# Moving the forget gates' elementwise arithmetic from VectorE to GpSimd in a hybrid attention encoder layer

## The chip, the cores and the metric

The kernel runs on one core of a Trainium2 chip. The metric is the device time of one execution in microseconds (us). The engines are TensorE (PE: matmuls, and PEld for its weight loads), VectorE (DVE), ScalarE (ACT), GpSimd (POOL) and SyncE (SP, which here only issues DMAs).

## What is computed

One layer of a streaming encoder for 512 prompt tokens and 64 sample tokens, 576 in all. The model width is 2048, with 16 heads of sliding-window attention (group A) and 16 heads of forgetting attention (group B). The part that the change touches is the forget gate: one number per token and group-B head.

```
z = h @ w_in                                    # queries, keys, values of A and B, and fz (16 columns)
logf = log_sigmoid(fz + b_f)
F = cumsum(logf)                                # over tokens; the sample continues the cache's sum
logit[t, s] (group B) += F[t] - F[s]
h = LN1(alpha*h + concat(oA, oB) @ w_o)
h = LN2(alpha*h + relu(h @ w_up)^2 @ w_down)
h = h + sigmoid(h @ w_pg + b_pg) * (p @ w_pe)
```

## The kernel before

Activations lie with features on the partitions and the 576 tokens along the free axis. Every large product is written as three matmuls, because each operand is split into a rounded high part and a low part (hi*hi, hi*lo, lo*hi). ACT makes the high part of a weight unit (`w_hi`, line 1141 is its copy helper) and DVE makes the low part by a subtraction (`w_lo`, line 1650). PE then runs "tiles" of 16 steps `c`, six matmuls of 288 columns in each step (line 633).

Attention is woven into these tiles. While PE makes the query tile of head pair q, it also does the attention of an earlier pair: at each step `c` one slot of `attend`. A slot has a score product (lines 885, 886, and 904, 905 for the sample's), the maximum on DVE (1773), the exponential on ACT (1217), a reciprocal and a normalisation on DVE (1778, 1781), a transposition on PE (938, 942), its copy-out on ACT, and the product with the values (960). The scores have two banks, so the score of slot j waits until the exponential of slot j-2 is done. The slots of a pair run from step 15 of one tile to step 12 of the next, and the first score of each pair lies about one tile after the first score of the pair before. Between its slots DVE also rotates the next pair's queries (1835, 1838, 1843) and makes their low parts (`query_lows`, 1819). GpSimd copies the high query halves to the other operand tensor (`second_queries`, cast at line 2397): PE's first score of a pair waits for both low parts and for both copies of that pair (semaphores `op_dve` and `second_ready`).

The forget gates are computed in rows of a 16-partition scratch area, `f_tmp`, which is laid over the accumulator `acc`, so the trace names its tile `acc`. The numerically careful log-sigmoid needs min, add, max, a reciprocal, three products, a comparison, an addition and a subtraction. Then three running sums (`tensor_tensor_scan`) give F. ACT rounds F to a high part (`F_HI`), and the low part and the two negated parts follow over 1088 columns. In the kernel before, DVE does all of this in `gates(k)`: step k = 16*att + c, so k = 18 to 31 lies among the attention slots of pair 0 and k = 32 to 44 among those of pair 1. The three engines' orders are written out by hand and each engine runs its instructions strictly in order; `chain` is a semaphore by which DVE waits for its own earlier results.

When the rows are complete (`f_rows` at 4), GpSimd issues 13 DMAs of them to DRAM (lines 2402 to 2406); the group-B attention reads them back about 115 us later.

The stretch in question has four pairs. Below, pair n's stretch runs from its first score to the next pair's first score. Weight units, attention and rotation are the same in each of them, and the gates lie in the stretches of pairs 0 and 1, with a tail at the start of pair 2's.

Of the kernel before, what the change touches and what calls it, by code (L numbers as in the profile page):

```python
# [13 lines left out]
TOK = PROMPT + SAMPLE  # L14
# [100 lines left out]
F_X, F_M, F_E, F_W, F_L, F_D, F_R, F_G = (TOK * k for k in range(2, 10))  # L115
F_SUM = F_G + TOK
F_ALL = TOK + PAST
F_HI = F_X
F_LO = F_HI + F_ALL
F_NHI = F_LO + F_ALL  # L120
F_NLO = F_SUM + F_ALL
F_C = F_NLO + F_ALL
F_ONE = F_C + PAST
# [121 lines left out]
def build(nc, t):  # L245

    f32, f32r = mybir.dt.float32, mybir.dt.float32r
    ACT, ALU = mybir.ActivationFunctionType, mybir.AluOpType
    AX = mybir.AxisListType.X
    outer = ExitStack()  # L250
    with outer:
# [3 lines left out]
        def sem(name):  # L255
            return outer.enter_context(nc.semaphore(name))
# [165 lines left out]
        def tile_ps(n):  # L422
# [32 lines left out]
        f_exp, f_arg, f_log, f_w, f_sum, f_hi, f_rows, f_saved = (sem(n) for n in (  # L455
            "f_exp", "f_arg", "f_log", "f_w", "f_sum", "f_hi", "f_rows", "f_saved"))
# [103 lines left out]
        f_tmp = acc[0:16, :, :].rearrange("p k t -> p (k t)")  # L560
# [1083 lines left out]
        def _(dve):  # L1644
            chain = Chain(dve, ch_dve)
            V = nc.vector
# [200 lines left out]
            def row(col, n=TOK):  # L1847
                return f_tmp[:, col:col + n]

            def rounded(col):  # L1850
                return f_tmp.bitcast(f32r)[:, col:col + F_ALL]
            def query_lows(att, i=None, dp=0):
                lows([(sq1[64:128, 0, 0:TOK], rot[0:64, :], sq1[0:64, 0, 0:TOK], SCALE),
                      (sq1[0:64, 1, 0:TOK], rot[64:128, :], sq1[64:128, 1, 0:TOK], SCALE)], OP_KV + 2 * att, i, 2 * dp)
# [20 lines left out]

            def gates(k):

                if k == 18:
                    chain.add(V.tensor_scalar(row(F_M), row(F_D), 0.0, None, ALU.min))
                if k == 19:  # L1880
                    chain.wait()
                    dve.wait_ge(f_w, 1)
                    chain.add(V.tensor_scalar(row(F_D), row(F_W), -1.0, None, ALU.add))
                if k == 20:
                    chain.wait()
                    chain.add(V.tensor_scalar(row(F_R), row(F_D), 2.0 ** -23, None, ALU.max))
                quarter = {21: 0, 23: 1, 24: 2, 25: 3}.get(k)
                if quarter == 0:
                    chain.wait()
                if quarter is not None:  # L1890
                    part = row(F_R + TOK // 4 * quarter, TOK // 4)
                    chain.add(V.reciprocal(part, part))
                if k == 26:
                    chain.wait()
                    chain.add(V.tensor_tensor(row(F_R), row(F_R), row(F_E), ALU.mult))
                if k == 28:
                    chain.wait()
                    dve.wait_ge(f_log, 1)
                    chain.add(V.tensor_tensor(row(F_L), row(F_L), row(F_R), ALU.mult))
                if k == 30:  # L1900
                    chain.add(V.scalar_tensor_tensor(row(F_D), row(F_D), 0.0, row(F_E), ALU.is_equal, ALU.mult))
                if k == 31:
                    chain.wait()
                    chain.add(V.tensor_tensor(row(F_L), row(F_L), row(F_D), ALU.add))
                if k == 33:
                    chain.wait()
                    chain.add(V.tensor_tensor(row(F_G), row(F_M), row(F_L), ALU.subtract))
                if k == 34:
                    chain.add(V.memset(row(F_X), 0.0))
                    chain.wait()  # L1910
                    dve.wait_ge(clogf_landed, 16)
                    chain.add(V.tensor_tensor_scan(row(F_SUM, PROMPT), row(F_X, PROMPT), row(F_G, PROMPT), 0.0, ALU.add, ALU.add))
                if k == 36:
                    chain.add(V.tensor_tensor_scan(row(F_SUM + TOK, PAST), row(F_X, PAST), row(F_C, PAST), 0.0, ALU.add, ALU.add))
                    chain.wait()
                    last = F_SUM + TOK + PAST - 1
                    V.tensor_tensor_scan(row(F_SUM + PROMPT, SAMPLE), row(F_X, SAMPLE), row(F_G + PROMPT, SAMPLE),
                                         row(last, 1), ALU.add, ALU.add).then_inc(f_sum, 1)
                if k == 41:
                    dve.wait_ge(f_hi, 1)  # L1920
                    V.tensor_tensor(rounded(F_LO), row(F_SUM, F_ALL), row(F_HI, F_ALL), ALU.subtract).then_inc(f_rows, 1)
                if k == 42:
                    V.tensor_scalar(rounded(F_NHI), row(F_HI, F_ALL), -1.0, None, ALU.mult).then_inc(f_rows, 1)
                if k == 44:
                    dve.wait_ge(f_rows, 2)
                    V.tensor_scalar(rounded(F_NLO), row(F_LO, F_ALL), -1.0, None, ALU.mult).then_inc(f_rows, 1)
                    V.memset(row(F_ONE), 1.0).then_inc(f_rows, 1)


            def swa_part(c, att, i=None, dp=0):  # L1930
# [11 lines left out]
            def swa_pair(q, att, i=None, dp=0):  # L1942
                split_at = SPLIT_AT if att else FIRST_SPLIT_AT
                for c in range(KT):
                    swa_part(c, att, i, dp)
                    if c in split_at:
                        ahead.upto(U_QA + 2 * q + split_at.index(c) + 2, i, 2 * dp)
                    if i is None:
                        gates(KT * att + c)
# [247 lines left out]
            def operands_lo(v):  # L2197

                dve.wait_ge(f_hi_done, v + 1)
                if v >= LATE:  # L2200
                    for (first, n, hi), (_, _, lo) in zip(late_staging(v, 0), late_staging(v, 1)):
                        ins = V.tensor_tensor(lo, f_blk[:, 1 + first:1 + first + n, :], hi, ALU.subtract)  # L2202
                    ins.then_inc(f_ready, 1)
                    return
                if v == 0:
                    V.tensor_tensor(f_blk_r[:, 1:8, :], f_blk[:, 1:8, :], stage_r[:, :, :], ALU.subtract).then_inc(f_ready, 1)
                    return
                V.tensor_tensor(staging(x_lo), f_blk[:, 1:8, :], staging(x_hi), ALU.subtract).then_inc(f_ready, 1)
# [125 lines left out]
        def _(pool):  # L2334
            P = nc.gpsimd
# [57 lines left out]
            def second_queries(pair):  # L2393

                for k, rows in enumerate((slice(0, 64), slice(64, 128))):
                    pool.wait_ge(op_act, OP_KV + 2 * pair + k + 1)
                    P.tensor_copy(sq2[rows, k, :], sq1[rows, k, 0:TOK]).then_inc(second_ready, 1)

            for pair in range(3):
                second_queries(pair)  # L2400
            pool.wait_ge(f_rows, 4)
            pool.dma_start(t["logf"], f_row(F_G, TOK)).then_inc(f_saved, 16)
            for k, (q, kk_, cc_) in enumerate(((F_HI, F_ONE, F_ONE), (F_LO, F_ONE, F_ONE), (F_ONE, F_NHI, F_NHI), (F_ONE, F_NLO, F_NLO))):
# [265 lines left out]
```

## Time and profile before

| | us |
|---|---|
| median of 3 runs | 2564.83 |
| lowest, highest | 2564.14, 2566.44 |
| the profiled execution | 2565.85 |
| its span, first to last instruction | 2564.3 |
| PE busy, DVE busy, ACT busy, POOL busy | 2521.9, 1779.8, 1129.6, 250.5 |

The profile is of one execution. Busy times of one engine can be compared with the length of a stretch; idle time of an engine that is not the bottleneck costs nothing. A name such as `acc<-acc` is the tensor written and the tensors read; an instruction on 16x576 works on 16 partitions and 576 elements in each. In a list of instructions in order of time a line may stand for several equal ones (x2), and the brackets name the idle time before it and what ended it.

### The profile page before, as it was taken

The page shows a single profiled execution, that of the slowest core. Times are in us where ns is not written, and L with a number is a line of the kernel's source. Part 1 is how long each engine was busy: PE and PEld are TensorE (multiplying, and loading weights), DVE is VectorE, ACT ScalarE, POOL GpSimd, SP SyncE. Part 2 cuts the span into 40 slices and gives each one's busy share as a digit, 9 for nine tenths or more (in the row PEclk, how much of TensorE's full clock was granted, in tenths as well). Part 3 has the DMA queues.
Part 4 walks back from the last instruction along what each step waited for, and adds up shares of the span by engine and source line. Part 5 has one row for each costly group of instructions (what it writes and reads, how often), then busy time and mean ns, then how long its engine had stood idle before and what let it go on. Part 6 is the DMA issues. An engine that isn't in the chain of part 4 may idle for free.

```text
span 2564.3 us, 47672 instructions
## 1 busy us (share of the span) xinstructions
PE 2521.9 (98%) x19265; PEld 2486.0 (97%) x19265; DVE 1779.8 (69%) x2316; ACT 1129.6 (44%) x1667; POOL 250.5 (10%) x377
## 2 busy tenths in 40 slices
PE   8999999999999999999999999999999999999998
PEld 7889999999999999999999999999999999999998
DVE  8887444445444888888888887888888888887522
ACT  5566444445322555555555555333333333335321
POOL 2121221122000001000000001100000000000000
PEclk9999999999999999999999999999999999999999
DMA  6321222222322345555555557986456646323331
GB/s 209 108 58 56 93 86 93 84 87 88 133 83 83 110 161 213 196 183 184 189 196 196 184 181 256 341 271 222 145 169 228 204 123 218 101 64 95 114 107 44
DMA packets 222315, 381.66 MB, mean 149 GB/s; under 512 B 17696, under 2 KB 153504, under 8 KB 220192
## 3 DMA queue, kind: packets, MB, share of 16 engines
q1 hardware_dynamic: 181936, 211.40, 26.4%
q0 software_dynamic: 38992, 166.42, 17.5%
q8 instruction: 153, 2.51, 0.4%
q10 hardware_dynamic: 1184, 0.92, 0.1%
q14 instruction: 50, 0.41, 0.0%
HBM read 293.01 MB, written 85.66 MB: 148 GB/s over the span
## 4 chain that ended last, share of the span: by engine, by line
PE 58%; DMA 1%; DVE 1%; SPq 1%; issue 0%; ACT 0%; POOL 0%; ACTq 0%; DVEq 0%
PE tile L726 34%; PE misc L726 15%; PE tile L633 8%; PE misc L633 1%; DMA raw<-in_w 1%; SPq L599 1%; DMA dop<-hid_operands 0%; PE misc L818 0%; DVE o_lo L2119 0%; PE misc L861 0%; DVE acc L1758 0%; ACT o_hi L1141 0%; DVE acc L1756 0%; DVE dop L2202 0%; DVE raw L2145 0%
## 5 line engine op out<-in xcount | busy, mean ns | idle before, releaser
L1141 ACT ACTIVATE o_hi<-raw 128x1024 fp32r<-128x1024 f32 x427 | 452.0, 1060 | 685.8 <-PE tile L726 230.5
L2119 DVE TENSOR_TENSOR o_lo<-raw,o_hi 128x1024 fp32r<-128x1024 f32 x427 | 522.2, 1223 | 177.0 <-ACT o_hi L1141 175.8
L633 PE MATMUL tile<-x_hi,w_hi 128*128 128x288 f32 (+1 forms) x2144 | 485.1, 304 | 0.9 <-DVE acc L1865 0.4
L633 PE MATMUL tile<-x_hi,w_lo 128*128 128x288 f32 (+1 forms) x2144 | 468.0, 296 | 0.0
L633 PE MATMUL tile<-x_lo,w_hi 128*128 128x288 f32 (+1 forms) x2144 | 467.0, 296 | 0.0
L726 PE MATMUL misc<-dop,o_hi 128*128 128x288 f32 x2048 | 412.9, 296 | 3.4 <-DVE acc L2177 2.7
L726 PE MATMUL tile<-t_r,o_hi 128*128 128x288 f32 x1856 | 370.3, 295 | 1.4 <-ACT c_two L1141 0.8
L633 PEld LDWEIGHTS tile<-x_hi,w_hi 128*128 128x128 f32 (+1 forms) x2144 | 341.9, 188 | 9.7 <-issue 5.9
L633 PEld LDWEIGHTS tile<-x_lo,w_hi 128*128 128x128 f32 (+1 forms) x2144 | 345.8, 188 | 1.3
L633 PEld LDWEIGHTS tile<-x_hi,w_lo 128*128 128x128 f32 (+1 forms) x2144 | 345.5, 187 | 1.3
L726 PEld LDWEIGHTS misc<-dop,o_hi 128*128 128x128 f32 x2048 | 328.2, 188 | 5.0 <-issue 4.1
L726 PE MATMUL tile<-dop,o_hi 128*128 128x288 f32 x1536 | 310.0, 296 | 0.0
L726 PE MATMUL misc<-dop,o_lo 128*128 128x288 f32 x1024 | 301.1, 294 | 0.0
L726 PEld LDWEIGHTS tile<-t_r,o_hi 128*128 128x128 f32 x1856 | 297.0, 188 | 1.8 <-DVE o_lo L2119 1.0
L1650 DVE TENSOR_TENSOR w_lo<-w_raw,w_hi 128x1024 fp32r<-128x1024 f32 x150 | 182.0, 1229 | 136.3 <-ACT w_hi L1141 136.0
L726 PE MATMUL tile<-t_r,o_lo 128*128 128x288 f32 x928 | 272.5, 294 | 0.0
L726 PEld LDWEIGHTS tile<-dop,o_hi 128*128 128x128 f32 x1536 | 246.3, 188 | 0.1
L726 PE MATMUL tile<-dop,o_lo 128*128 128x288 f32 x768 | 225.8, 294 | 0.0
L726 PE MATMUL tile<-x_hi,o_hi 128*128 128x288 f32 x696 | 204.9, 294 | 0.0
L726 PE MATMUL tile<-x_hi,o_lo 128*128 128x288 f32 x696 | 204.9, 294 | 0.0
L726 PE MATMUL tile<-x_lo,o_hi 128*128 128x288 f32 x696 | 204.9, 294 | 0.0
L726 PEld LDWEIGHTS misc<-dop,o_lo 128*128 128x128 f32 x1024 | 192.9, 188 | 0.0
(309 smaller groups left out, 3651.8 us busy)
## 6 DMA issues: line engine op xcount, KB each, us to landing
w_raw<-in_w SPq DMA_DIRECT2D x150, 512.0 KB, 3.6
raw<-in_w SPq DMA_DIRECT2D x512, 128.0 KB, 2.8
dop<-hid_operands POOLq DMA_DIRECT2D x56, 1152.0 KB, 8.6
raw<-in_w SPq DMA_DIRECT2D x116, 512.0 KB, 4.5
hid_operands<-x_hi POOLq DMA_DIRECT2D x29, 1008.0 KB, 5.0
hid_operands<-x_lo POOLq DMA_DIRECT2D x29, 1008.0 KB, 6.8
h_rows<-acc POOLq DMA_DIRECT2D x8, 1152.0 KB, 4.9
acc<-h_rows POOLq DMA_DIRECT2D x6, 1152.0 KB, 8.1
```

The costliest lines, as they stand in the source:

```text
L599: sp.dma_start(dst_[:, r, b], src_[:, :, par, row, :]).then_inc(raw_landed[n % 2][q], 16)
L633: ins = nc.tensor.matmul(dst[:, h, :], w, x[:, h * HALF:(h + 1) * HALF], start=first and a == 0, stop=last and a == 2)
L726: ins = nc.tensor.matmul(dst, w, b, start=first and a == 0, stop=last and a == 2, skip_group_check=True)
L1141: return nc.scalar.activation(out, in_, func, scale=scale)
L1650: V.tensor_tensor(w_lo[:, ring_slot(u), :], w_raw[:, ring_slot(u), :], w_hi[:, ring_slot(u), :], ALU.subtract)\
L2119: V.tensor_tensor(o_lo[g % 3][:, :], raw[n % 2][SOURCE[s]][:, :], o_hi[g % 3][:, :], ALU.subtract)\
```

## The change

GpSimd takes thirteen of DVE's gate instructions. DVE's combined comparison and product (`is_equal`, `mult`) becomes two on GpSimd, so GpSimd gets fourteen. The four quarter reciprocals and the three running sums stay on DVE. The handshakes: `f_w` counts GpSimd's steps and `f_arg` DVE's reciprocals. DVE waits for `f_w` at 5 ahead of the first reciprocal and at 11 ahead of the first running sum. The new instructions stand between `second_queries(0)`, `second_queries(1)` and `second_queries(2)` in GpSimd's order.

```
@@ DVE, gates(k): the steps at k = 18, 19, 20, 26, 28, 30, 31, 33, 41, 42 and 44 are removed; what is left
                 quarter = {21: 0, 23: 1, 24: 2, 25: 3}.get(k)
                 if quarter == 0:
-                    chain.wait()
+                    dve.wait_ge(f_w, 5)
                 if quarter is not None:
                     part = row(F_R + TOK // 4 * quarter, TOK // 4)
-                    chain.add(V.reciprocal(part, part))
...
+                    V.reciprocal(part, part).then_inc(f_arg, 1)
                 if k == 34:
-                    chain.add(V.memset(row(F_X), 0.0))
-                    chain.wait()
+                    dve.wait_ge(f_w, 11)
                     dve.wait_ge(clogf_landed, 16)
                     chain.add(V.tensor_tensor_scan(row(F_SUM, PROMPT), row(F_X, PROMPT), row(F_G, PROMPT), 0.0, ALU.add, ALU.add))
...
@@ GpSimd
-            for pair in range(3):
-                second_queries(pair)
...
+            second_queries(0)
+            pool.wait_ge(f_w, 1)
+            P.memset(row(F_X), 0.0).then_inc(f_w, 1)
+            P.tensor_scalar(row(F_M), row(F_D), 0.0, None, ALU.min).then_inc(f_w, 1)
+            pool.wait_ge(f_w, 3)
+            P.tensor_scalar(row(F_D), row(F_W), -1.0, None, ALU.add).then_inc(f_w, 1)
+            pool.wait_ge(f_w, 4)
+            P.tensor_scalar(row(F_R), row(F_D), 2.0 ** -23, None, ALU.max).then_inc(f_w, 1)
+            second_queries(1)
+            pool.wait_ge(f_arg, 5)
+            P.tensor_tensor(row(F_R), row(F_R), row(F_E), ALU.mult).then_inc(f_w, 1)
+            pool.wait_ge(f_w, 6)
+            pool.wait_ge(f_log, 1)
+            P.tensor_tensor(row(F_L), row(F_L), row(F_R), ALU.mult).then_inc(f_w, 1)
+            pool.wait_ge(f_w, 7)
+            P.tensor_scalar(row(F_D), row(F_D), 0.0, None, ALU.is_equal).then_inc(f_w, 1)
+            pool.wait_ge(f_w, 8)
+            P.tensor_tensor(row(F_D), row(F_D), row(F_E), ALU.mult).then_inc(f_w, 1)
+            pool.wait_ge(f_w, 9)
+            P.tensor_tensor(row(F_L), row(F_L), row(F_D), ALU.add).then_inc(f_w, 1)
+            pool.wait_ge(f_w, 10)
+            P.tensor_tensor(row(F_G), row(F_M), row(F_L), ALU.subtract).then_inc(f_w, 1)
+            pool.wait_ge(f_hi, 1)
+            P.tensor_tensor(rounded(F_LO), row(F_SUM, F_ALL), row(F_HI, F_ALL), ALU.subtract).then_inc(f_rows, 1)
+            P.tensor_scalar(rounded(F_NHI), row(F_HI, F_ALL), -1.0, None, ALU.mult).then_inc(f_rows, 1)
+            pool.wait_ge(f_rows, 2)
+            P.tensor_scalar(rounded(F_NLO), row(F_LO, F_ALL), -1.0, None, ALU.mult).then_inc(f_rows, 1)
+            P.memset(row(F_ONE), 1.0).then_inc(f_rows, 1)
+            second_queries(2)
             pool.wait_ge(f_rows, 4)
             pool.dma_start(t["logf"], f_row(F_G, TOK)).then_inc(f_saved, 16)
```

GpSimd's order before, from the query copies on (a COPY here is the cast of `second_queries`; the six are pairs 0 to 2):

```order
L2397 COPY sq<-sq 64x576 [waits op_act] x6
L2402 DMA out_logf<-acc 16x576 [waits f_rows]
L2404 DMA rows_q<-acc 16x576
L2405 DMA rows_k<-acc 16x576
L2406 DMA rows_c<-acc 16x512
```

GpSimd's order in the changed kernel at the same place, from the copies of pair 1 to those of pair 2:

```order
L2361 COPY sq<-sq 64x576 [waits op_act] x2
L2379 TENSOR_TENSOR acc<-acc 16x576 [waits f_arg]
L2382 TENSOR_TENSOR acc<-acc 16x576 [waits f_log,f_w]
L2384 TENSOR_SCALAR acc<-acc 16x576 [waits f_w]
L2386 TENSOR_TENSOR acc<-acc 16x576 [waits f_w]
L2388 TENSOR_TENSOR acc<-acc 16x576 [waits f_w]
L2390 TENSOR_TENSOR acc<-acc 16x576 [waits f_w]
L2392 TENSOR_TENSOR acc<-acc 16x1088 [waits f_hi]
L2393 TENSOR_SCALAR acc<-acc 16x1088
L2395 TENSOR_SCALAR acc<-acc 16x1088 [waits f_rows]
L2396 MEMSET acc 16x576
L2361 COPY sq<-sq 64x576 [waits op_act] x2
```

Six dependent instructions now follow pair 1's copies, and four on the gate rows stand ahead of pair 2's copies, which before stood directly behind pair 1's.

DVE's order in the slots of pair 1, around the first running sum (printed as SCALAR_TENSOR_TENSOR on 16x512); `-` is before, `+` the change:

```order
-L1907 TENSOR_TENSOR acc<-acc 16x576 [waits ch_dve]
 L1773 TENSOR_REDUCE stat<-misc 128x1 [waits scored]
 L1778 RECIPROCAL stat<-stat 128x1 [waits exp_done]
 L1781 TENSOR_SCALAR s_p<-s_p,stat 128x257 [waits ch_dve]
 L1835 TENSOR_TENSOR rot<-z_t,cos_t 128x576 [waits z_ready,op_dve]
-L1909 MEMSET acc 16x576
-L1912 SCALAR_TENSOR_TENSOR acc<-acc 16x512 [waits clogf_landed,ch_dve]
+L1885 SCALAR_TENSOR_TENSOR acc<-acc 16x512 [waits clogf_landed,f_w]
 L1773 TENSOR_REDUCE stat<-misc 128x1 [waits scored]
 L1778 RECIPROCAL stat<-stat 128x1 [waits exp_done]
```

The running sum keeps its place between two attention slots, and waits now for GpSimd (`f_w`) where it waited for DVE's own chain.

## Rows read from the trace of the kernel before

**Rows 1.** Busy time by stretch, from each pair's first score to the next pair's; columns as printed.

```profile
core 0: us, PE busy (x) PEld busy (x) DVE busy (x) ACT busy (x) POOL busy (x), PEclk, DMA share, GB/s
96.97:119.97 23.00, 20.60 (x171) 18.69 (x170) 21.57 (x46) 12.72 (x39) 1.75 (x2) 1.00 0.23 69
119.97:146.24 26.27, 21.38 (x171) 18.77 (x169) 23.43 (x48) 13.21 (x39) 2.20 (x2) 1.00 0.13 41
146.24:167.85 21.61, 20.30 (x169) 18.79 (x169) 18.21 (x40) 13.12 (x40) 8.60 (x15) 1.00 0.28 72
167.85:188.24 20.39, 19.89 (x170) 18.66 (x169) 15.99 (x38) 13.03 (x39) 2.33 (x2) 1.00 0.19 53
```

**Rows 2.** Waits of PE, 96 to 147 us: waiter <- releaser: total us, times, longest.

```profile
PE misc L885 <- ACT s_p L1217: 2.7, 3, 1.5
PE misc L938 <- ACT s_pt L1141: 1.7, 3, 1.0
PE misc L938 <- DVE s_p L1781: 1.5, 1, 1.5
```

**Rows 3.** Busy time by stretch of DVE's instructions on the tile acc alone.

```profile
96.97:119.97 23.00, 6.37 (x8) 1.00 0.23 69
119.97:149.00 29.03, 9.80 (x12) 1.00 0.15 40
```

**Rows 4.** DVE's reciprocals and running sums on acc: count, ns min/median/max, first and last start.

```profile
L1892 DVE RECIPROCAL acc<-acc x4: 1029/1036/1041, 108.1 to 115.7; 16x144 f32<-16x144 f32 x4
...
L1912 DVE TENSOR_TENSOR_SCAN acc<-acc x1: 1211/1211/1211, 127.1 to 127.1; 16x512 f32<-16x512 f32 x1
L1914 DVE TENSOR_TENSOR_SCAN acc<-acc x1: 1212/1212/1212, 131.6 to 131.6; 16x512 f32<-16x512 f32 x1
L1917 DVE TENSOR_TENSOR_SCAN acc<-acc x1: 339/339/339, 132.9 to 132.9; 16x64 f32<-16x64 f32 x1
```

**Rows 5.** Timeline: POOL casts beside DVE instructions that read PSUM and SBUF.

```profile
284.80 1.54 DVE L1819 SCALAR_TENSOR_TENSOR fq<-tile,fq 64x576 fp32r<-64x576 f32 x2 [3.97 <-ACT fq L1141]
285.04 0.66 POOL L2353 CAST fq<-fq 64x576 fp32r<-64x576 f32 x1 [5.28 <-ACT fq L1141]
285.87 0.67 POOL L2353 CAST fq<-fq 64x576 fp32r<-64x576 f32 x1 [0.17 <-POOL fq L2353]
```

**Rows 6.** Timeline: POOL casts beside DVE instructions with two SBUF inputs.

```profile
184.64 1.89 DVE L1819 SCALAR_TENSOR_TENSOR sq<-rot,sq 64x576 fp32r<-64x576 f32 x2 [0.53 <-ACT sq L1141]
184.67 2.39 POOL L2397 CAST sq<-sq 64x576 fp32r<-64x576 f32 x2 [17.99 <-ACT sq L1141]
```

**Rows 7.** Groups of POOL instructions, 0 to 40 us: busy us, mean ns.

```profile
L2368 POOL TENSOR_SCALAR sq<-ident_f 4x64 fp32r<-4x64 f32 x16 | 5.8, 362 | 1.3
...
L2361 POOL MEMSET sq<- 64x576 f32 x2 | 1.1, 572 | 0.1
```

**Rows 8.** Timeline of POOL and DVE from pair 1's query copies to the first running sum.

```profile
116.39 1.81 POOL L2397 CAST sq<-sq 64x576 fp32r<-64x576 f32 x2 [21.82 <-ACT sq L1141]
...
119.62 1.23 DVE L1650 TENSOR_TENSOR w_lo<-w_raw,w_hi 128x1024 fp32r<-128x1024 f32 x1
...
125.46 0.36 DVE L1781 TENSOR_SCALAR s_p<-s_p,stat 128x257 f32<-128x257 f32 x1
125.73 0.75 DVE L1835 TENSOR_TENSOR rot<-z_t,cos_t 128x576 f32<-128x576 f32 x1
...
127.11 1.21 DVE L1912 TENSOR_TENSOR_SCAN acc<-acc 16x512 f32<-16x512 f32 x1
```

**Rows 9.** Timeline of DVE in pair 3's stretch, which has no gates.

```profile
172.17 0.75 DVE L1835 TENSOR_TENSOR rot<-z_t,cos_t 128x576 f32<-128x576 f32 x1
```

**Rows 10.** Timeline of ACT, POOL and PE: F rounded, pair 2's copies, its first score.

```profile
137.42 1.09 ACT L1141 ACTIVATE acc<-acc 16x1088 fp32r<-16x1088 f32 x1
...
142.53 2.26 POOL L2397 CAST sq<-sq 64x576 fp32r<-64x576 f32 x2 [24.33 <-ACT sq L1141]
...
146.24 0.33 PE L885 MATMUL misc<-sk,sq 128*128 128x128 f32 x1
```

More of the change, by code:

```diff
@@ L1848, in row @@
                 return f_tmp[:, col:col + n]
-            def rounded(col):
-                return f_tmp.bitcast(f32r)[:, col:col + F_ALL]
             def query_lows(att, i=None, dp=0):
@@ L1876, in gates @@
             def gates(k):
-                if k == 18:
-                    chain.add(V.tensor_scalar(row(F_M), row(F_D), 0.0, None, ALU.min))
-                if k == 19:
-                    chain.wait()
-                    dve.wait_ge(f_w, 1)
-                    chain.add(V.tensor_scalar(row(F_D), row(F_W), -1.0, None, ALU.add))
-                if k == 20:
-                    chain.wait()
-                    chain.add(V.tensor_scalar(row(F_R), row(F_D), 2.0 ** -23, None, ALU.max))
                 quarter = {21: 0, 23: 1, 24: 2, 25: 3}.get(k)
                 if quarter == 0:
-                    chain.wait()
+                    dve.wait_ge(f_w, 5)
                 if quarter is not None:
                     part = row(F_R + TOK // 4 * quarter, TOK // 4)
-                    chain.add(V.reciprocal(part, part))
[L1893 to L1907, printed above, removed]
+                    V.reciprocal(part, part).then_inc(f_arg, 1)
                 if k == 34:
-                    chain.add(V.memset(row(F_X), 0.0))
-                    chain.wait()
+                    dve.wait_ge(f_w, 11)
                     dve.wait_ge(clogf_landed, 16)
@@ L1918, in gates @@
                                          row(last, 1), ALU.add, ALU.add).then_inc(f_sum, 1)
[L1919 to L1927, printed above, removed]
             def swa_part(c, att, i=None, dp=0):
@@ L2397, in second_queries, with row, rounded @@
                     P.tensor_copy(sq2[rows, k, :], sq1[rows, k, 0:TOK]).then_inc(second_ready, 1)
-            for pair in range(3):
-                second_queries(pair)
+            def row(col, n=TOK):
+                return f_tmp[:, col:col + n]
+            def rounded(col):
+                return f_tmp.bitcast(f32r)[:, col:col + F_ALL]
+            second_queries(0)
[27 more added lines that the diff above has]
+            second_queries(2)
             pool.wait_ge(f_rows, 4)
```

## The prediction, written before the change was run

> **What bounds the kernel now.** I read the busy times first, then the stretches of the pairs, then who waits for whom in them, then the order in time around the gates. Over the whole span PE is the bound, as the table above shows, so the change can only act where PE waits for DVE. The stretches of the four pairs show the place [rows 1]: the same weight and attention work takes 20.39 us in pair 3's stretch, without gates, but 23.00 in pair 0's, 26.27 in pair 1's and 21.61 in pair 2's. That is 2.61 + 5.88 + 1.22 = 9.7 us over three times the clean stretch, and it is all that can be won. In these stretches DVE is busy 21.57 of 23.00 us and 23.43 of 26.27, against 15.99 of 20.39 without gates, so there DVE is the bound. PE's waits agree [rows 2]: its scores wait for exponentials (2.7 us) and its transpositions for normalised rows and their copies (1.5 and 1.7), and all of these follow DVE's maximum or normalisation.
>
> **What leaves DVE.** Its work on the gate rows is 6.37 + 9.80 = 16.17 us [rows 3]. What stays is four reciprocals at 1.036 and three running sums, 4.14 + 1.21 + 1.21 + 0.34 = 6.90 us [rows 4]. So 9.27 us leave. With 15.99 us of other work, 4.14 us of reciprocals and 2.76 of sums, DVE would fit into 20.39 us in both stretches on the average; but reciprocals and sums still lie between slots.
>
> **What GpSimd pays for each instruction.** The trace of before has no two-input arithmetic on GpSimd. Its nearest row is the cast of 64x576, 0.67 us with an issue gap of 0.17 [rows 5]; the partitions work side by side, so 16x576 costs the same. A one-input operation is taken at 0.67 (at most 0.36 more, the whole of a tiny tensor_scalar [rows 7]), a memset at 0.57 [rows 7]. For two inputs the ends are 0.67, if both stream together, and 2.4, if they are read one after the other and DVE holds them up as it does the casts below. I take 2 x 0.67 = 1.33, reading in turn without the hold-up, and add the hold-up by place. No run here shows the price of a two-input instruction yet; the Trainium skill, "GPSIMD Engine Reference", section "Performance versus the Vector engine", gives 2.6 cycles per element at 1.2 GHz, an estimate of 1.25 us for 576 elements, and calls GpSimd the wrong choice for such work. By that the first chain below would be 0.4 us shorter.
>
> The two engines disturb each other. Two casts beside DVE instructions with one PSUM input take 0.66 + 0.17 + 0.67 = 1.50 us and DVE's two 1.54 [rows 5]. Beside two SBUF inputs the casts take 2.39 and DVE's two 1.89 [rows 6]. GpSimd lost 0.89 of 1.50, or 0.6 us for each us of such DVE work beside it, and DVE 0.35. By the Trainium skill, "SBUF — State Buffer", section "SBUF: two separate sides", the pair of ports is an exclusive lock, and whoever comes second waits for the other's whole instruction. The trace agrees in kind, but strict turns would need 1.50 + 1.54 = 3.04 us where rows 6 end after 2.42; by strict turns the sum below would be about 2 us longer.
>
> **Part 1, pair 0's slots.** 6.37 - 4.14 = 2.2 us leave DVE here [rows 3, 4]: three one-input operations among the slots and a product behind them. On GpSimd the three run beside pair 0's first scores, hold DVE's low-part subtractions and normalisations up in turn (3 x 0.67 x 0.35 = 0.7), and are long done when the first reciprocal asks for them. I count this part at nothing, for it moves the end only through the next part: the next chain cannot start before GpSimd has made pair 1's copies, and these would start earlier by what is left of the gain but then run fully beside DVE's low parts, 2.39 in place of 1.81 us [rows 6, 8]. Their end stays at 116.39 + 1.81 = 118.2.
>
> **Part 2, the new wait at the first running sum.** Six dependent instructions follow: five with two inputs, one with one. Alone they take 5 x (1.33 + 0.17) + 0.67 + 0.17 = 8.34 us. Beside them DVE runs the low-part subtraction (1.23), three normalisations (at most 0.36 each) and the rotation's first product (0.75) [rows 8], some 2.9 us of two-input or full-rate SBUF work, which costs 0.6 x 2.9 = 1.75. The chain ends at 118.2 + 8.34 + 1.75 = 128.3, and the running sum starts at about 128.4. Before, it started at 127.11 [rows 8]. DVE, rid of its six gate instructions ahead of the sum, stands there earlier: in the clean stretch the product ahead of it ends 172.17 + 0.75 - 167.85 = 5.07 us after the first score [rows 1, 9], here at about 125.0. So DVE waits 3.4 us, and behind that wait stand the maximum and the normalisation of the next slots, for which ACT's exponential and then PE's score wait. DVE's gain in this stretch is spent: the sums, ACT's rounding and all of PE's slots after them come 1.3 us later than before.
>
> **Part 3, pair 2's copies.** ACT's rounding ended at 137.42 + 1.09 = 138.5 [rows 10], now 139.8. GpSimd then does a two-input and two one-input operations on 1088 columns (1088/576 = 1.89 times: 2.52 + 1.27 + 1.27), a memset (0.57) and two gaps (0.34): 5.97 us, with another 0.6 x (1.23 + 0.77) = 1.2 for the subtraction and the first query low part beside them. It is free at 147.0, and only then makes pair 2's copies, which before started at 142.53 [rows 10]; with 1.81 us for both they end at 148.8. PE would be at the first score at 146.24 + 1.3 = 147.5. So that score comes at about 148.9, 2.7 us later than before. DVE is free of its two 1088-column operations there, but PE waits for both, so this wins nothing.
>
> **Part 4, pair 2's slots.** The last two gate operations no longer stand in front of the first maximum. DVE has no gates here, so the stretch goes back to 20.39: 1.2 us won [rows 1]. The 13 row DMAs start behind the copies, as before, and have 115 us until they are read.
>
> **The sum.** 2.7 - 1.2 = +1.5 us on the profiled execution's 2565.85, that is 2567.3. That execution is 1.0 us above the median of the three runs, so I predict 2566.3. No change, slightly on the slow side: less than the 0.2% (5.1 us) that a measurement of this kernel can tell from none.
>
> **Rivals.**
> - GpSimd is quick enough and does not disturb DVE: with 0.67 us for every operation the chain takes 6 x 0.84 = 5.0 us and is done before DVE asks. Then pair 0's stretch wins about 1.2 us, the running sum starts 5.07 us after a first score at 118.8, at 123.8, 3.3 us earlier than before; pair 2's copies are not late (138.5 - 3.3 + 4 x 1.27 = 140.3, before ACT has the queries), and pair 2's stretch wins 1.2. In all -4.5 us, 2560.3. For it: PE idles for DVE alone in these stretches. Against it: rows 6, and one read for two inputs at no extra cost. It would be faster by over 0.2% only if the reciprocals and sums left were covered too.
> - GpSimd's chain becomes the bound: if every new instruction is held up as the casts are (2.39 / 1.33 = 1.8 times), the first chain takes 5 x (2.4 + 0.17) + 1.2 + 0.17 = 14.2 us, and the sum starts 5.3 us late; the second takes 4.5 + 2 x 2.3 + 0.9 = 10.0 us, and pair 2's first score comes at 138.5 + 5.3 + 10.0 + 2.4 = 156.2, 10 us late. With 1.2 us won back: +8.8 us, 2573.6. It decides from the point where the two chains together take 4 us more than I count. For it: in the slots DVE is busy nearly all the time. Against it: DVE's maxima read PSUM alone, and in rows 5 a PSUM input cost GpSimd nothing. The exclusive lock named above would push this way.
>
> **How the numbers follow.** The forecast has a chance of 0.65, with a range of its own of 2563.5 (two inputs at 1.0 us) to 2569 (one-input operations at 1.03); the first rival 0.21, the second 0.14. The range over all takes in the first rival and the lower part of the second: 2559.5 to 2571.5. Faster by over 0.2% means under 2559.7: a quarter of the first rival, 0.06. Slower by over 0.2% means over 2570.0: the second rival and the edge of the forecast, 0.15. The rest, 0.79, is no change.
>
> **What would show it.** In the changed profile: DVE's busy time in the stretches of pairs 0 and 1 falls by some 7 us, yet these stretches are not shorter together; DVE's running sum stands idle 3 us for a GpSimd instruction; PE's first score of pair 2 waits a us or more for GpSimd's copy; pair 2's stretch is near 20.4. A GpSimd product on 16x576 well under 1 us, or no wait of DVE for GpSimd, would make the forecast wrong toward the first rival; a running sum later than 130 us toward the second.

## The result, and the profile after

| | before | changed |
|---|---|---|
| median, us | 2565.44 (12 runs) | 2571.89 (12 runs) |
| lowest, highest | 2559.79, 2568.46 | 2569.22, 2574.79 |
| the profiled execution, its span | 2565.85, 2564.3 | 2569.76, 2568.2 |

The ratio is 1.0026, with a 95% interval of 1.0019 to 1.0034: slower, by 6.45 us between the medians. The forecast was 2566.3 us; the result lies just above the range, which ended at 2571.5.

The first view of the changed kernel is the one that answers to [rows 1]: busy time by stretch, from each pair's first score to the next pair's.

```profile
core 0: us, PE busy (x) PEld busy (x) DVE busy (x) ACT busy (x) POOL busy (x), PEclk, DMA share, GB/s
96.63:118.55 21.92, 20.27 (x170) 18.66 (x169) 20.64 (x42) 12.94 (x39) 8.30 (x6) 1.00 0.24 73
118.55:151.33 32.78, 23.58 (x171) 21.29 (x169) 19.80 (x41) 13.69 (x40) 20.73 (x13) 0.90 0.16 46
151.33:171.86 20.53, 20.03 (x168) 18.75 (x169) 16.02 (x37) 12.92 (x39) 8.32 (x15) 1.00 0.21 53
171.86:192.25 20.39, 19.89 (x170) 18.66 (x169) 16.08 (x38) 13.03 (x39) 2.34 (x2) 1.00 0.19 53
```

The whole story is in it. Pair 0's stretch is 1.08 us shorter than before, pair 2's is 1.08 shorter, and pair 1's is 6.51 longer, though DVE is busy 3.6 us less in it. From pair 0's first score to pair 3's it is 75.23 us, where it was 70.88: +4.35. PE's clock is granted at 0.90 in pair 1's stretch; it was 1.00 before.

PE's waits in pair 1's stretch, to be held against [rows 2]:

```profile
PE misc L885 <- ACT s_p L1217: 4.7, 1, 4.7
PE misc L885 <- POOL sq L2361: 2.7, 1, 2.7
PE misc L938 <- DVE s_p L1781: 1.5, 1, 1.5
```

Before, three short waits for scores made up 2.7 us. Now one wait lasts 4.7: DVE's running sum stands idle 4.24 us for GpSimd (the brackets below), and the next maximum on DVE, ACT's exponential and so PE's next score stand behind it. And there is a wait of a new kind: pair 2's first score waits 2.7 us for GpSimd's copy. The timelines show both. First DVE's subtraction for a weight's low part (`w_lo`) ahead of pair 1's slots, its running sum (the row that answers to the last of [rows 8]), ACT's rounding and PE's first score of pair 2 ([rows 10]):

```profile
117.43 2.35 DVE L1650 TENSOR_TENSOR w_lo<-w_raw,w_hi 128x1024 fp32r<-128x1024 f32 x1
...
127.89 1.21 DVE L1885 TENSOR_TENSOR_SCAN acc<-acc 16x512 f32<-16x512 f32 x1 [4.24 <-POOL acc L2390]
138.20 1.09 ACT L1141 ACTIVATE acc<-acc 16x1088 fp32r<-16x1088 f32 x1
151.33 0.30 PE L885 MATMUL misc<-sk,sq 128*128 128x128 f32 x1 [2.73 <-POOL sq L2361]
```

Then GpSimd, from its first one-input operation to pair 2's copies; the number before the engine is the duration:

```profile
94.94 2.66 POOL L2372 TENSOR_SCALAR acc<-acc 16x576 f32<-16x576 f32 x1
97.68 2.26 POOL L2374 TENSOR_SCALAR acc<-acc 16x576 f32<-16x576 f32 x1
100.03 1.65 POOL L2376 TENSOR_SCALAR acc<-acc 16x576 f32<-16x576 f32 x1
114.98 1.80 POOL L2361 CAST sq<-sq 64x576 fp32r<-64x576 f32 x2 [13.31 <-ACT sq L1141]
116.87 1.82 POOL L2379 TENSOR_TENSOR acc<-acc 16x576 f32<-16x576 f32 x1
118.77 2.28 POOL L2382 TENSOR_TENSOR acc<-acc 16x576 f32<-16x576 f32 x1
121.14 1.66 POOL L2384 TENSOR_SCALAR acc<-acc 16x576 f32<-16x576 f32 x1
122.88 2.05 POOL L2386 TENSOR_TENSOR acc<-acc 16x576 f32<-16x576 f32 x1
125.01 1.39 POOL L2388 TENSOR_TENSOR acc<-acc 16x576 f32<-16x576 f32 x1
126.47 1.39 POOL L2390 TENSOR_TENSOR acc<-acc 16x576 f32<-16x576 f32 x1
139.37 2.55 POOL L2392 TENSOR_TENSOR acc<-acc 16x1088 fp32r<-16x1088 f32 x1 [11.51 <-ACT acc L1141]
141.89 3.95 POOL L2393 TENSOR_SCALAR acc<-acc 16x1088 fp32r<-16x1088 f32 x1
145.92 3.28 POOL L2395 TENSOR_SCALAR acc<-acc 16x1088 fp32r<-16x1088 f32 x1
149.17 0.57 POOL L2396 MEMSET acc<- 16x576 f32 x1
149.70 1.38 POOL L2361 CAST sq<-sq 64x576 fp32r<-64x576 f32 x2
```

Counted from each kernel's own pair 1's first score, the first running sum comes 9.34 us after it, where it came 7.14 (+2.20); from the sum to ACT's rounding it is 10.31 us in both; from the rounding to pair 2's first score 13.13 us, where it was 8.82 (+4.31). With the two stretches that got shorter: -1.08 + 2.20 + 4.31 - 1.08 = +4.35.

### The profile page after: what moved, and what is told of

It reads as the page before. It is cut to its first block, busy times and chain, and to the rows that moved or that the text cites. A ratio compares the mean times of both kernels' runs of the same rounds, so it can differ in the third digit from the quotient of the medians.

```text
span 2568.2 us, 47672 instructions
## 1 busy us (share of the span) xinstructions
PE 2523.2 (98%) x19265; PEld 2488.4 (97%) x19265; DVE 1774.2 (69%) x2303; ACT 1130.7 (44%) x1667; POOL 277.1 (11%) x391
## 4 chain that ended last, share of the span: by engine, by line
PE 57%; SPq 1%; DVE 1%; DMA 1%; issue 0%; ACT 0%; POOL 0%; ACTq 0%; DVEq 0%; POOLq 0%
PE tile L726 34%; PE misc L726 14%; PE tile L633 8%; SPq L599 1%; PE misc L633 1%; DMA raw<-in_w 0%; PE misc L818 0%; DMA acc<-h_rows 0%; ACT o_hi L1141 0%; DVE o_lo L2083 0%; PE misc L861 0%; DVE raw L2109 0%; DVE acc L1758 0%; DVE acc L1756 0%; DVE acc L2143 0%
```

## The experiments

Every comparison below has its own runs of the kernel before on the same chip. Stretches, in us, from the first scores in each profile; "sum" is from pair 0's first score to pair 3's, against 70.88 before:

| kernel | pair 0 | pair 1 | pair 2 | sum | against before | ratio of medians, 95% |
|---|---|---|---|---|---|---|
| before | 23.00 | 26.27 | 21.61 | 70.88 | | |
| changed | 21.92 | 32.78 | 20.53 | 75.23 | +4.35 | 1.0026 (1.0019 to 1.0034) |
| changed, again | 21.94 | 33.28 | 22.75 | 77.97 | +7.09 | 1.0021 (1.0008 to 1.0034) |
| copies first | 21.95 | 28.30 | 21.52 | 71.77 | +0.89 | 1.0005 (0.9996 to 1.0014) |
| sums later | 21.95 | 30.45 | 20.54 | 72.94 | +2.06 | 1.0016 (1.0007 to 1.0025) |
| last rows on DVE | 21.94 | 28.44 | 21.63 | 72.01 | +1.13 | 1.0004 (0.9995 to 1.0013) |
| head only | 21.95 | 26.89 | 20.54 | 69.38 | -1.50 | 0.9993 (0.9979 to 1.0008) |
| sums in the gap | 21.92 | 23.36 | 21.76 | 67.04 | -3.84 | 0.9997 (0.9981 to 1.0012) |
| the same, again | 21.94 | 26.33 | 21.69 | 69.96 | -0.92 | 0.9993 (0.9984 to 1.0002) |
| gap, all on DVE | 22.98 | 23.11 | 21.68 | 67.77 | -3.11 | 0.9987 (0.9974 to 1.0000) |
| the same, again | 23.00 | 23.04 | 21.73 | 67.77 | -3.11 | 0.9988 (0.9979 to 0.9997) |
| head and gap | 21.93 | 22.46 | 21.77 | 66.16 | -4.72 | 0.9985 (0.9976 to 0.9994) |

**What a GpSimd instruction costs.** The disputed term by itself: behind all other work of the kernel before, one GpSimd instruction after the other, each waiting for the one ahead, on three shapes. Left out below: a second memset, a `tensor_scalar` with rounded output, one with `is_equal`, and a subtraction with rounded output.

```
+            for parts, n in ((16, 576), (16, 1088), (128, 576)):
...
+                    one(P.memset(a, 1.0))
...
+                    one(P.tensor_copy(c_, a))
+                    one(P.tensor_scalar(c_, a, 0.0, None, ALU.min))
+                    one(P.tensor_scalar(c_, a, -1.0, None, ALU.mult))
...
+                    one(P.tensor_tensor(c_, a, b_, ALU.mult))
```

> The kernel before, with 54 extra GpSimd instructions behind its last output, one after the other, when every other engine is idle: memset, copy, tensor_scalar (min, times -1, times -1 with a rounded result, is_equal) and tensor_tensor (product, difference with a rounded result) on 16x576, 16x1088 and 128x576. They have no part in the result. In the changed kernel a one-input operation on 16x576 took 1.65 to 2.66 us and on 1088 columns 3.28 and 3.95, where I had counted 0.67 and 1.27. Theory 1, the instruction is slow by itself: tensor_scalar alone takes about 1.6 us on 576 columns and about 3 us on 1088, the two-input product about 1.35, and the partitions make no difference. Theory 2, DVE's port use stretches it: alone it takes 0.7 and 1.3 us, like the copy.

Groups of GpSimd instructions at the end of that kernel (busy us, mean ns of one):

```profile
L2577 POOL TENSOR_SCALAR acc<-acc 16x1088 f32<-16x1088 f32 x2 | 5.9, 2957 | 0.2
L2580 POOL TENSOR_TENSOR acc<-acc 16x1088 f32<-16x1088 f32 x2 | 4.9, 2463 | 0.2
...
L2577 POOL TENSOR_SCALAR acc<-acc 128x576 f32<-128x576 f32 x2 | 3.3, 1656 | 0.2
...
L2577 POOL TENSOR_SCALAR acc<-acc 16x576 f32<-16x576 f32 x2 | 3.3, 1650 | 0.2
...
L2580 POOL TENSOR_TENSOR acc<-acc 16x576 f32<-16x576 f32 x2 | 2.8, 1386 | 0.2
...
L2575 POOL COPY acc<-acc 16x576 f32<-16x576 f32 x2 | 1.3, 652 | 0.1
...
L2574 POOL MEMSET acc<- 16x576 f32 x2 | 1.1, 568 | 0.1
```

With every other engine idle, a one-input `tensor_scalar` on 16x576 takes 1.65 us: 2.5 times the copy of the same data, and more than the two-input product's 1.39. The operation (min, mult, is_equal), the rounding of the output and the number of partitions change little: all eight groups on 576 columns lie between 1.64 and 1.67 us. So the two one-input operations of the tail take 2 x 2.96 us by themselves, and no disturbance by DVE is needed to explain most of what the profile shows (3.95 and 3.28).

**Copies first.** Only GpSimd's order is changed: pair 2's copies go ahead of the tail.

```
+            second_queries(2)
             pool.wait_ge(f_hi, 1)
...
-            second_queries(2)
             pool.wait_ge(f_rows, 4)
```

> The changed kernel with pair 2's query copies moved ahead of GpSimd's four last gate instructions. Theory A, pair 2's copies stand behind slow gate rows: PE's wait of 2.7 us for the copy goes, pair 2's first score comes at about 148.6 instead of 151.3, pair 1's stretch is 30.0 instead of 32.8 us, and the total is about 2569 (ratio 1.0014 to before). Rival A2, the gate rows only move into pair 2's slots and hold DVE up there: pair 2's stretch grows from 20.4 to over 22 us and the total stays near 2572. Theory B, the wait at the first running sum is the whole loss: nothing changes, 2572.

Pair 1's stretch in it:

```profile
119.71:148.01 28.30, 22.23 (x170) 20.65 (x169) 19.86 (x41) 13.85 (x40) 12.32 (x9) 0.88 0.13 38
```

PE no longer waits for a copy, and the stretch is 4.5 us shorter than the change's (28.30 for 32.78). The loss of 6.45 us is down to 1.1, which the interval no longer tells from none. The expectation took away only PE's wait of 2.7 us and so had 30.0. The rest is PE's clock. In the change's first profile it was at half ahead of that wait:

```profile
140.00:143.60 3.60, 3.60 (x26) 2.95 (x24) 1.49 (x1) 1.33 (x2) 3.60 (x2) 0.53 0.02 5
```

There PE came to the wait 30.05 us after pair 1's first score. Here its low clock lies earlier, from 128.9 to 135.7 us, and PE reaches pair 2's first score after 28.30 us. The tail now runs beside pair 2's slots, and there pair 2's stretch gives back 1.0 of it (21.52 for 20.53). What is left of pair 1's loss, 2.03 us, is the first wait: the running sum stands idle 4.24 us for GpSimd, as in the change, and starts 2.16 us later than before. Behind it nothing is lost, in spite of the low clock: from the sum to ACT's rounding it is 10.3 us, as before the change, and from there to pair 2's first score 8.7 us for 8.82.

**Sums later.** Only the places of the sums are changed, by three and two steps, so that GpSimd's chain is done before DVE asks.

```
-                if k == 34:
+                if k == 37:
                     dve.wait_ge(f_w, 11)
...
-                if k == 36:
+                if k == 38:
```

> The changed kernel with the first running sum three slots later (step 37 for 34) and the other two at step 38 for 36, so that DVE asks for GpSimd's chain when it is about done (about 9.3 us after pair 1's first score). Theory B: DVE's wait of 4.2 us and PE's of 4.7 go, with them the stretches of half clock in pair 1's slots; the sums are done at about 133 as in the changed kernel. If B is the whole loss, pair 2's first score comes at about 142, and the total is about 2562 (ratio 0.999). If A holds as well, the copies still stand behind 10 us of gate rows: pair 2's first score comes at about 146, PE waits 4 us for the copy, and the total is about 2567 (1.0005).

The sum waits no more, and ACT's rounding comes 17.5 us after pair 1's first score, as before the change. The stretch is 2.33 us shorter than the change's, and the copies are still late: PE waits 2.7 us for one.

```profile
150.15 0.30 PE L885 MATMUL misc<-sk,sq 128*128 128x128 f32 x1 [2.70 <-POOL sq L2361]
```

So both waits are real, and the copies' is the larger. With both at work about 2567 us was expected; the median is 2569.3, which is 4.2 above before, while the one profile has +2.06. What the other runs have more is not known. The first 4.24 us were not free to win either: without the wait, DVE works beside GpSimd's last three instructions (124.00 to 129.42 us) and is held up. DVE's normalisations and a rotation product at that place in this kernel:

```profile
125.22 1.00 DVE L1781 TENSOR_SCALAR s_p<-s_p,stat 128x257 f32<-128x257 f32 x1
126.24 1.93 DVE L1838 TENSOR_TENSOR rot<-z_t,sin_t 32x576 f32<-32x576 f32 x1
...
128.73 0.85 DVE L1781 TENSOR_SCALAR s_p<-s_p,stat 128x257 f32<-128x257 f32 x1
```

Before, without GpSimd beside them, such instructions take 0.36, 0.75 and 0.36 ([rows 8]): 2.3 us lost in three instructions.

**Last rows on DVE.** The tail goes back to DVE at its old steps, 41, 42 and 44; the rest is the change.

```
+                if k == 41:
+                    dve.wait_ge(f_hi, 1)
+                    V.tensor_tensor(rounded(F_LO), row(F_SUM, F_ALL), row(F_HI, F_ALL), ALU.subtract).then_inc(f_rows, 1)
...
-            pool.wait_ge(f_hi, 1)
-            P.tensor_tensor(rounded(F_LO), row(F_SUM, F_ALL), row(F_HI, F_ALL), ALU.subtract).then_inc(f_rows, 1)
...
```

> The changed kernel with the last four gate instructions (low part, two negated parts, memset of ones) back on DVE where they were. Theory A: PE's wait for the copy goes, pair 2's first score at about 148.6, pair 2's stretch back to 21.6 for the two instructions ahead of its first maximum; 1.5 us less than the change, about 2570 (1.0019). Theory B: no change, 2572. If DVE's 1088-column operations delay the query low parts again, up to 2573.

```profile
118.98:147.42 28.44, 23.04 (x171) 21.10 (x169) 20.99 (x43) 13.64 (x39) 11.08 (x8) 0.88 0.13 38
```

It agrees with the copies-first kernel from the other side: 28.44 us for pair 1, no wait for a copy, and a time that the interval does not tell from before. About 2570 us was expected and 2567.0 measured; the difference is again that PE had the full clock ahead of pair 2's first score. Of the change's loss in pair 1, 6.51 us, the tail ahead of the copies makes 4.3 to 4.5, and the wait at the first sum 2.0 to 2.2.

**The change again.** The same kernel once more.

> The change unaltered, on the chip of the next three. If the loss lies where the first profile shows it (stretch of pair 1 32.78 us against 26.27, pair 0's 1.1 us shorter, pair 2's 1.2 us shorter), this profile has the same three stretches within 0.5 us and the median is again 5 to 7.5 us above before. If the part of the measured loss that the first profile does not show (6.45 us by the medians, 3.9 us by the two profiles) is a cost of the change outside of the gates, the same place elsewhere is longer than before in this profile too; if it is chance, this profile's surplus outside the stretches lies anywhere between -5 and +5 us.

The place is the same, and GpSimd's times are the same within 0.1 us but for the last `tensor_scalar` (3.81 for 3.28). But PE waits 4.8 us for the copy, not 2.7, and pair 2's stretch is 22.75. The longer wait by itself costs little: PE's low clock lay earlier this time (129.7 to 136.4 us), so it came to the wait after 28.47 us and not after 30.05, and the copy itself is 0.5 us later. Busy time around pair 2's first score at 152.06, with the granted clock in the seventh column:

```profile
147.20:149.00 1.80, 0.05 (x1) 0.00 (x0) 0.00 (x0) 0.00 (x0) 1.80 (x1) 1.00 0.42 80
149.00:152.06 3.06, 0.00 (x0) 0.03 (x1) 0.00 (x0) 0.00 (x0) 3.00 (x5) 0.68 0.31 125
152.06:157.50 5.44, 5.44 (x25) 5.44 (x26) 1.73 (x7) 1.91 (x7) 5.44 (x12) 0.55 0.30 65
157.50:162.00 4.50, 4.50 (x38) 4.50 (x37) 3.94 (x12) 2.77 (x12) 0.58 (x2) 1.00 0.12 28
```

While PE idles, its clock falls to half (1.2 GHz), and stays there until some 5 us into the new pair; PE is busy all the time then, and so the pair takes 2.2 us longer than in the first profile, which has no half clock there. So two executions of one program differ by 2.7 us in these stretches alone, +4.35 and +7.09 against before. The measured differences, 6.45 and 5.2 us, lie between them, so no other cost of the change has to be assumed. How many of the other runs had the half clock there is not known.

**Head only.** GpSimd gets the memset and the three one-input operations ahead of the reciprocals; the rest is before's. Against the kernel before:

```
-            for pair in range(3):
-                second_queries(pair)
+            second_queries(0)
...
+            P.memset(row(F_X), 0.0).then_inc(f_w, 1)
+            P.tensor_scalar(row(F_M), row(F_D), 0.0, None, ALU.min).then_inc(f_w, 1)
...
+            second_queries(1)
+            second_queries(2)
```

> Only the clearing and the three one-input operations ahead of the reciprocals are GpSimd's; products, difference and the last three rows are VectorE's again. Theory (GpSimd work is free where nobody waits for it): pair 0's stretch stays at 21.9 us as with the whole change (1.1 shorter than before), pair 1's and 2's are before's 26.3 and 21.6, and the time is 1 us below before: ratio 0.9996, within what a measurement can tell. Rival (VectorE is held up by GpSimd as much as it is spared): pair 0's stretch 23.0, ratio 1.000; the 1.1 us of the change's profile then came from the product behind the reciprocals alone.

```profile
96.85:118.80 21.95, 20.30 (x171) 18.67 (x169) 20.63 (x43) 12.98 (x39) 6.61 (x5) 1.00 0.25 74
```

Pair 0's stretch is 21.95: that gain is from these operations and none other, though each of the three takes GpSimd 1.6 to 2.7 us. Nobody waits for them. Pairs 1 and 2 do not have the 26.3 and 21.6 us that were expected, but 26.89 and 20.54: PE's clock was at half from 136.9 to 140.3 us, pair 2's first score came later by it, and DVE had done more of the tail by then. Together the two are 0.45 us shorter than before, about the memset that left DVE. The time is not told from before (0.9979 to 1.0008).

**Sums in the gap.** DVE is idle behind its last normalisation of a pair, while ACT and PE finish the next queries. The sums go there (k = 40 and 41), ACT's rounding behind pair 2's queries (44), and the tail to DVE at 45 to 47; GpSimd keeps the chain ahead of the sums.

```
-                if k == 34:
+                if k == 40:
                     dve.wait_ge(f_w, 11)
...
-                if k == 39:
+                if k == 44:
                     act.wait_ge(f_sum, 1)
...
+                if k == 45:
+                    dve.wait_ge(f_hi, 1)
```

> The chain ahead of the running sums is GpSimd's as in the change, but VectorE takes the sums behind its last normalisation (some 8 us later), ACT's rounding stands behind pair 2's queries, and the last three rows are VectorE's, at the start of pair 2's slots. Theory (the change loses by two waits for GpSimd, at the first sum and at pair 2's copies, and by what follows from PE's idling): neither wait is left; pair 0's stretch 21.9, pair 1's 20.4 clean + 2.3 hold-up of VectorE by GpSimd (as where the sums came later) + at most 1 of the sums = 23 to 24, pair 2's 21 to 21.5; together 66 to 67.5 against before's 70.9, the time 3.5 to 4.5 us below before, ratio 0.9984. Rival (GpSimd's arithmetic itself, beside VectorE, costs more than the waits): pair 1's stretch stays above 26 us, ratio 1.000 or more.

The stretches came out as the theory had them (23.36; 67.04 together), the time did not: 1.0 us below before. Hence the next two.

**The same places with all arithmetic on DVE.** The kernel before, with its first sum at k = 40 in place of 34, the others at 41 for 36, ACT's rounding at 44 for 39, and the tail at 45, 46 and 47 for 41, 42 and 44:

```
                 if k == 34:
                     chain.add(V.memset(row(F_X), 0.0))
+                if k == 40:
                     chain.wait()
...
```

> No arithmetic on GpSimd: before's kernel with the same later places for the sums, ACT's rounding and the last three rows. Tells what in the version with the later sums is from the places and what from GpSimd. If the places alone win: pair 0's stretch 23.0, pair 1's 26.3 less the 2.8 us of the sums = 23.5 to 24, ratio 0.999. If GpSimd's share is worth as much: pair 1's stretch about 25 here (the two products, the addition and the difference, 0.75 us each, stay among the slots) against 23.5 with GpSimd.

Pair 1's stretch with GpSimd's chain (the kernel just above), then with all on DVE:

```profile
118.44:141.80 23.36, 20.75 (x171) 18.73 (x169) 22.09 (x41) 13.72 (x40) 11.06 (x8) 1.00 0.16 46
119.36:142.47 23.11, 21.01 (x170) 18.76 (x169) 22.26 (x46) 13.56 (x40) 1.75 (x2) 1.00 0.16 46
```

It is 23.11 us without GpSimd. DVE has five instructions more and is busy for as long (22.26 us for 22.09): what GpSimd's chain takes off DVE there, it gives back by the hold-up. The gain in this stretch is from the places.

**Three versions once more.** The kernel with GpSimd's chain and the later places again; the one with all on DVE again; and a new one with the head on GpSimd, as in the head-only kernel, and the rest on DVE at the later places, so that its diff is the two above together.

> The version with GpSimd's chain and the later places once more: its stretches together were 3.8 us shorter than before's, its median only 1.0 us below before's. If the stretches carry over to the time, the ratio is now near 0.9985; if something outside of them takes 3 us back, it is again near 0.9997 and the rest of its profile is longer than before's.

> The version with the later places and all gate arithmetic on VectorE once more, to be compared with the two beside it: stretches together 67.8 us, ratio 0.9988 as before; against the one with GpSimd's chain the same within 1 us if GpSimd's arithmetic brings nothing once nobody waits for it.

> Both parts that won, together: GpSimd does only the clearing and the three one-input operations ahead of the reciprocals; the rest is VectorE's, with the sums, ACT's rounding and the last three rows at the later places. If the two gains add, pair 0's stretch is 21.95 us as with the head alone, pair 1's 23.1 less the clearing of 0.5 us, pair 2's 21.7: together 66.3 against before's 70.9, so 4.6 us below before, ratio 0.9982. If GpSimd's share is given back later, the stretches together stay at the 67.8 of the later places alone and the ratio at 0.9988.

With GpSimd's chain, the same program now took 26.33 us for pair 1, not 23.36. A stretch of the execution at the lower clock is the difference; first the repetition, from 126.26 us on, then the earlier one at the same distance from its first score:

```profile
126.26:128.60 2.34, 1.04 (x8) 0.80 (x7) 2.27 (x4) 0.27 (x1) 1.09 (x1) 1.00 0.00 0
128.60:130.00 1.40, 1.06 (x4) 0.82 (x4) 1.34 (x3) 0.56 (x3) 0.00 (x0) 0.56 0.00 0
130.00:132.00 2.00, 2.00 (x15) 1.57 (x15) 1.87 (x6) 0.79 (x3) 0.00 (x0) 0.50 0.00 0
132.00:134.00 2.00, 2.00 (x11) 2.00 (x11) 1.12 (x3) 0.62 (x3) 0.00 (x0) 0.50 0.04 8
134.00:136.00 2.00, 2.00 (x12) 2.00 (x12) 1.68 (x5) 0.79 (x3) 0.00 (x0) 0.60 0.00 0
```

```profile
126.44:128.78 2.34, 0.95 (x7) 0.54 (x6) 2.24 (x5) 0.84 (x3) 1.72 (x1) 1.00 0.00 0
128.78:130.18 1.40, 1.40 (x18) 1.23 (x17) 1.30 (x5) 0.59 (x3) 0.00 (x0) 1.00 0.00 0
130.18:132.18 2.00, 1.86 (x16) 1.62 (x14) 1.87 (x5) 1.09 (x4) 0.00 (x0) 1.00 0.00 0
```

In both, PE is busy under half of the time while DVE is held up beside GpSimd's last products; in one the clock falls afterwards and in the other it does not, at a price of 3.0 us. That fits the medians, 1.0 and 1.1 us below before, between the two profiles' -3.84 and -0.92; how many of the other runs had the low clock is not known. With all arithmetic on DVE both profiles have the full clock, both sums are 67.77, and the medians are 3.2 and 2.7 us below.

The head and the gap together are the best version: 66.16 us, ratio 0.9985 (0.9976 to 0.9994), 2561.55 us, faster than before and, by the two ratios, about 10 us faster than the change. The two gains add (4.72 us in the stretches, 3.7 in the medians).

## Why the prediction was wrong, point by point

**What bounds the kernel: right.** DVE was the bound in pairs 0 and 1. That its busy time fell by 3.6 us in pair 1's stretch brought nothing there, because DVE and PE then waited for the moved work itself.

**What GpSimd pays: the step that failed.** The prediction took a one-input operation at the cast's 0.67 us, with "at most 0.36 more", and a two-input one at twice the cast, 1.33. The second was right: 1.39 alone. The first was wrong by a factor of 2.5: 1.65 alone on 576 columns, and 2.96 on 1088 for the 1.27 in the sum. The nearest row was of another instruction. Another row spoke against it: [rows 7] have a `tensor_scalar` of only 64 columns at 0.36 us, over half of a cast's 0.67 for a ninth of the columns, and I took that for a fixed cost.

The Trainium skill, "GPSIMD Engine Reference", section "Performance versus the Vector engine", gives about 2.6 cycles per element for a two-input `tensor_tensor` and 1.8 for a tight loop at best, at 1.2 GHz: estimates of 1.25 and 0.86 us for 576 elements. The runs nearly agree with the first (1.39). A one-input `tensor_scalar` took 1.65 us, far above the second; the measurement decides.

**Part 1, counted at nothing: a gain of 1.08 us.** The three operations moved out of pair 0's slots shorten them, and pair 1's copies did start earlier without running slower (1.80 us, not the 2.39 that I feared).

**Part 2, the wait at the first sum: right, by two errors that cancel.** From pair 0's first score the sum came 1.1 us later than before (31.26 for 30.14); 1.3 was forecast, and a wait of 4.24 for 3.4. The chain began 1.08 us earlier, by part 1, and its one `tensor_scalar` took 1.0 us more; that the two nearly cancel is luck.

**Part 3, pair 2's copies: mis-sized.** GpSimd's tail was to take 7.2 us and took 10.4, from 139.37 to 149.74: the two one-input operations make 7.2 of it where 2.5 were counted. From the rounding to pair 2's first score the prediction had 10.2 us (138.7 to 148.9) and the trace has 13.13; against the kernel before that is +4.31 where the working has +1.4. The experiment with the copies first takes 4.5 us out. With the price measured alone in place of the cast's, the tail's sum grows by 2 x (2.96 - 1.27) = 3.4 us, and the forecast from 2566.3 to 2569.7.

**Part 4: right.** Pair 2's stretch is 20.53, 20.4 was forecast, where the clock stays up. In all, parts 2 to 4 measured +1.1, +4.3 and -1.1 us in the first profile, where +1.3, +1.4 and -1.2 were counted: part 3 is the error.

**The rivals.** The second named the place and the direction (the tail of GpSimd ahead of the copies), but by another cause, every instruction held up by DVE 1.8 times. In the trace the first chain was held up little: 10.6 us of instructions where 5 x 1.39 + 1.65 = 8.6 would be their lone price, 2.0 us for the 1.75 that the forecast had. The first rival fell: GpSimd did hold DVE up.

**Not foreseen at all: PE's clock.** No term of the sum had it. In the first profile's pair 1 it costs nothing, since GpSimd's tail ends later than PE in any case; in the repetition it costs 2.2 us in pair 2. With the right price the forecast would have been 2569.7, and the median is 2571.9; the median of the kernel before, 2564.83 from three runs and 2565.44 from twelve, is 0.6 of the gap. The clock may be the rest, but this is not shown, for only two executions of the change were profiled.

## What to carry to other kernels

Price an instruction on another engine by that instruction and shape, not by a cheaper one of the same data: on GpSimd here a `tensor_scalar` cost 2.5 copies. What decides is not who computes but who waits: work given to an in-order engine must not stand ahead of a short piece (two copies, 1.4 us) that the bottleneck needs, and a slow engine is free only for results that nobody asks for soon. Before moving work to another engine, look for an idle place on the one that has it: the sums put some 9 us later, with the rounding and the last rows behind them, brought about 3 us, and the best that moved arithmetic brought by itself was 1.5 us, in the stretches of the head-only kernel.

## What the runs showed of the hardware that was not expected

- GpSimd's one-input `tensor_scalar` (1.65 us on 16x576) is slower than its two-input `tensor_tensor` (1.39); 128 partitions cost what 16 do (1.66, 1.40).
- Between DVE and GpSimd either can lose. DVE's subtraction for a weight's low part took 2.35 us beside GpSimd's first products where it takes 1.23, a product on GpSimd 2.28 for 1.39, and in the kernel with later sums DVE's rotation product 1.93 for 0.75. DVE's maxima, which read PSUM, kept their 0.42 us beside them.
- PE's granted clock fell to half, 1.2 GHz, for 3.4 or 6.8 us at a time in the gates' stretches of seven of the twelve profiles in the table, and in none of the others. After a wait of 4.7 to 4.8 us it always fell. After one of 2.7 us it did not in the changed kernel's first profile; in the kernel with later sums it did after one of 2.8 us and did not after one of 2.7; after short waits of up to 1.6 us it did in one execution of a program and not in another. What decides in these cases was not settled.
- The rest of the program differs between executions too: span less the sum of the three stretches is 2487.6 to 2499.6 us over the profiles, whatever the kernel. A single profile's span tells nothing about a change of 4 us; the stretches do.
